# A fused diffusion layer: two retention chunks read from the projection stage's buffers, tables and gate weights loaded in the last projection block

**Profiler page.** One profiled execution on the slowest core, in us unless ns is written; L12 is line 12 of the kernel. 1 busy time (PEld: TensorE's weight loads), 2 busy tenths in 40 slices (PEclk: granted clock), 3 DMA queues, 4 the chain that ended last, 5 costly groups with the idle time before them and its releaser, 6 DMA issues.

```text
span 2447.8 us, 49359 instructions; the slowest of 8 cores (2394.7 to 2447.8 us)
## 1 busy us (share of the span) xinstructions
PE 2313.7 (95%) x15770; PEld 1307.7 (53%) x15770; DVE 1418.4 (58%) x2943; ACT 1079.7 (44%) x1656; POOL 988.0 (40%) x1582
## 2 busy tenths in 40 slices
PE   6998989898967999999999998999999999999998
PEld 2444445444545777777777774444444444444443
DVE  1367766776664455555555547667777445554452
ACT  3356656665664333333333325555555223432241
POOL 1133322332124655655555543534434334433433
PEclk9999999999987999999999999899999999999999
DMA  9988667776559343344334252993251322233113
GB/s 253 219 176 182 156 161 178 182 169 145 141 147 282 104 136 109 103 137 124 110 114 123 89 177 82 159 141 83 42 122 52 110 62 83 76 110 110 52 59 95
DMA packets 292652, 315.31 MB, mean 129 GB/s; under 512 B 112992, under 2 KB 242032, under 8 KB 290928
## 3 DMA queue, kind: packets, MB, share of 16 engines
q1 hardware_dynamic: 266816, 275.97, 39.6%
q0 software_dynamic: 25584, 36.18, 11.0%
HBM read 246.75 MB, written 114.57 MB: 148 GB/s over the span
## 4 chain that ended last, share of the span: by engine, by line
PE 81%; DVE 5%; DMA 5%; issue 4%; ACT 3%; SPq 1%; POOL 1%; DVEq 0%; ACTq 0%; POOLq 0%
PE psum_all L2020 25%; PE psum_all L2051 12%; PE psum_all L1580 9%; PE psum_all L932 7%; PE psum_all L1593 5%; PE psum_all L1643 4%; PE psum_all L1602 4%; PE psum_all L923 3%; PE psum_all L1589 2%; DVE t_hx L1102 2%; DMA t_h2b<-hx2T 2%; DVE t_T L1186 1%; PE psum_all L1014 1%; PE psum_all L466 1%; DMA t_war<-w_ada 1%
## 5 line engine op out<-in xcount | busy, mean ns | idle before, releaser
L2020 PE MATMUL psum_all<-t_h2b,t_wu 128*128 128x512 bf16 x2816 | 651.8, 397 | 2.4 <-DMA t_h2b<-hx2T 2.4
L2020 PEld LDWEIGHTS psum_all<-t_h2b,t_wu 128*128 128x128 bf16 x2816 | 285.2, 101 | 366.3 <-issue 135.1
L2072 ACT ACTIVATE t_ct<-psum_all,t_cv 128x512 f32<-128x512 f32 x352 | 273.1, 779 | 277.8 <-PE psum_all L2020 273.9
L2118 DVE SCALAR_TENSOR_TENSOR t_ct<-psum_all,t_cv,t_ct 128x512 f32<-128x512 f32 x352 | 261.5, 748 | 156.9 <-ACT t_ct L2072 155.7
L932 PE MATMUL psum_all<-t_w,t_hx 128*128 128x512 bf16 x1344 | 319.6, 382 | 19.8 <-DVE t_hx L1102 9.8
L1580 PE MATMUL psum_all<-t_hx,t_wg 128*128 128x256 bf16 x2048 | 251.2, 277 | 0.2 <-DVE t_m L1805 0.2
L2125 DVE SCALAR_TENSOR_TENSOR t_ct<-psum_all,t_cv,t_ct 128x512 f32<-128x512 f32 x352 | 246.4, 742 | 0.0
L1580 PEld LDWEIGHTS psum_all<-t_hx,t_wg 128*128 128x128 bf16 x2048 | 202.1, 99 | 32.2 <-issue 0.5
L1702 ACT ACTIVATE t_th<-psum_all 128x512 f32<-128x512 f32 x128 | 76.5, 597 | 302.1 <-PE psum_all L1580 302.1
L932 PEld LDWEIGHTS psum_all<-t_w,t_hx 128*128 128x128 bf16 x1344 | 120.8, 98 | 156.4 <-issue 28.6
L1805 DVE SCALAR_TENSOR_TENSOR t_m<-t_th,psum_all 128x512 f32<-128x512 f32 x128 | 87.8, 686 | 178.3 <-PE psum_all L1593 178.0
(11 more groups left out here) (168 smaller groups left out, 3580.2 us busy)
## 6 DMA issues: line engine op xcount, KB each, us to landing
t_xt<-x SPq DMA_DIRECT2D x61, 512.0 KB, 5.5
t_war<-w_ada SPq DMA_DIRECT2D x128, 128.0 KB, 4.1
x<-t_x SPq DMA_DIRECT2D x32, 512.0 KB, 3.9
t_h2b<-hx2T SPq DMA_DIRECT2D x16, 1024.0 KB, 11.1
t_x1b<-x SPq DMA_DIRECT2D x32, 512.0 KB, 5.5
y<-t_x SPq DMA_DIRECT2D x32, 512.0 KB, 3.6
t_hTlo<-hT_lo SPq DMA_DIRECT2D x8, 1408.0 KB, 9.8
vr<-t_vrs SPq DMA_DIRECT2D x34, 256.0 KB, 4.8
```

The costliest lines, as they stand in the source:

```text
L2020: i = w.e.matmul(banks[RB[(N2 + u) % 6]][:, 0:FB], wu[:, k, part * 1408 + fp * 128:part * 1408 + (fp + 1) * 128], h2b_r[q % 2][:, k, :], s ...
L2072: w.e.activation(ct_all[:, F % 3, part, 0:FB], banks[RB[(N2 + u) % 6]][:, 0:FB], AF.Identity, scale=cw[:, fch, 2:3], bias=cbias[:, fch:fch ...
L2118: w.e.scalar_tensor_tensor(ct[:, 1:FB + 1], pu[:, 0:FB], cw[:, fch, 1:2], ct[:, 1:FB + 1], ALU.mult, ALU.add).then_inc(S5["v_c1"].sem, 1)
```

**Old kernel.**

| what | before |
|---|---|
| runs, us | 2429.04, 2793.27, 2803.73 |
| profiled execution, its own time / span of its slowest core, us | 2449.68 / 2447.8 |
| spans of the 8 cores in it, us | 2394.7 to 2447.8 |
| TensorE matmul busy, share of span | 2313.7 us, 95% |
| VectorE / ScalarE / GpSimd busy | 58% / 44% / 40% |
| share of TensorE in the chain that ended last | 81% |
| stage 1 of the slowest core | to about 712 us |
| join of the two stages | about 710 to 795 us |
| retention chunks in steady run | from about 795 us |

**Reference program.**

```python
def _ret_scan(q, k, v, log_g, s0, strict):      # chunks of L = 128 tokens
    dmat = jnp.where(keep, jnp.exp(lg * jnp.maximum(diff, 0.0)), 0.0)
    xi, zeta = jnp.exp(lg * (pos + 1.0)), jnp.exp(lg * (L - 1.0 - pos))
    def step(state, qkv):
        scores = einsum('bhld,bhmd->bhlm', qc, kc) * dmat
        out = scores @ vc + (qc @ state) * xi
        state = g_chunk * state + einsum('bhmd,bhmv->bhdv', kc * zeta, vc)
    ...
h = modulate(rmsnorm(x)); q, k, v, rq, rk, rv, rg, ga, gb = split(h @ w_in)
o_na  = neighbourhood_attention(q, k, v)        # plus 256 context keys
o_ret = norm(retention_fwd(rq, rk, rv) + retention_bwd(rq, rk, rv)) * silu(rg)
x = x + g1 * (sigmoid(ga) * (o_na @ w_pna) + sigmoid(gb) * (o_ret @ w_pret)) @ w_out
x = x + g2 * conv_ffn(modulate(rmsnorm(x)))
return rmsnorm(x)
```

**Modification.** Chunks 0 and 1 of stage 2 (the last two token tiles of stage 1) read keys, queries and values from the SBUF buffers in which stage 1 left them, and chunk 0 its forward state too; their stores to DRAM are left out. The decay tables are computed in four parts in the last block instead of in the join, and the gate weights `wrg` (2 MB) are loaded in the last block. For room, the projection weights are seven tensors instead of one, and the first two input blocks of stage 2 have a buffer of their own. The join has 17 slots instead of 22. The attention output of the last block goes to stage 2 within SBUF. The slots of the x tiles and of two query tiles in each block are moved, and two context groups at the start change places. Loads of vectors for the MLP come at chunk 8. The core of the diff (functions for loads, tables and GpSimd follow the same pattern):

```diff
-    w1 = T("t_w1", [128, 8, 3584], BF16)
+    w1 = {kind: T("t_w1" + kind, [128, 8, 512], BF16) for kind in ("r1", "k", "v", "q", "rq", "rk", "r0")}
...
-    groups = ([("k", 8, c) for c in range(4)] + [("v", 8, 32), ("v", 8, 33)] + [("k", 0, c) for c in range(4)]
+    groups = ([("k", 8, c) for c in range(4)] + [("k", 0, c) for c in range(4)] + [("v", 8, 32), ("v", 8, 33)]
...
-        x_at[i_ if n_ == 0 else 25 + 4 * i_ if n_ == 1 else slot0(n_ - 1) + 7 * i_ + 4] = m
+        x_at[i_ if n_ == 0 else 25 + 4 * i_ if n_ == 1 else slot0(n_ - 1) + 7 * i_] = m
...
-        q_at[slot0(t // 4) + (17, 21, 26, 29)[t % 4]] = t
+        q_at[slot0(t // 4) + (17, 20, 26, 29)[t % 4]] = t
...
-    join_pe = {4: [("sc", 0)], 5: [("st", 0), ("st", 1)], 7: [("rg", 0)], 8: [("rg", 1)], 9: [("out", 0), ("out", 1)],
-               14: [("sc", 1)], 15: [("st", 2), ("st", 3)], 16: [("tr", 0)], 17: [("rg", 2)], 18: [("rg", 3)],
-               19: [("out", 2), ("out", 3)]}
+    join_pe = {2: [("sc", 0)], 3: [("st", 0), ("st", 1)], 4: [("rg", 0)], 5: [("rg", 1)], 6: [("out", 0), ("out", 1)],
+               8: [("sc", 1)], 9: [("st", 2), ("st", 3)], 10: [("tr", 0)], 11: [("rg", 2)], 12: [("rg", 3)],
+               13: [("out", 2), ("out", 3)]}
...
     def sp1_kr(w, t):
+        if t in (30, 31):
+            return
...
-            if s == NS:
-                w.wait_ge(S1["g_qk"], 64)
+            if s == slot0(7) + 14:
+                w.wait_ge(S1["p_ip"], slot0(7) + 12)
                 w.e.dma_start(out=c2[:, :], in_=cst2_d[:, 0:768]).then_inc(S2["c2_ld"].sem, 16)
+            if s == slot0(7) + 23:
+                w.wait_ge(S2["v_tab"], 16)
+                w.wait_ge(S2["a_tab"], 16)
+                w.wait_ge(S2["wb_st"], 16 * 60)
+                w.e.dma_start(out=wrg[:, :, :], in_=rows_k(wgb_d[:, 0:1024])).then_inc(S2["wrg_ld"].sem, 16)
+            if s == NS + 1:
+                w.wait_ge(S1["p_ip"], NS)
+                w.wait_ge(S1["s0_st"], 16)
+                w.e.dma_start(out=S[:, :], in_=s0_d[:, :]).then_inc(S2["s0_ld"].sem, 16)
+                w.wait_ge(hx_st[0], 16 * 5)
+                w.wait_ge(hx_st[1], 16 * 4)
+                sp2_hx(w, 0)
+                w.wait_ge(S1["sf_st"], 16 * 31)
+                w.e.dma_start(out=sfi_all[:, 1, :], in_=sf_d[30, :, :]).then_inc(sfi_ld[1].sem, 16)
...
+    def K2(j):
+        return qkr_all[:, (31 - j) % 2, 512:1024] if j < 2 else K_all[:, j % 2, :]
+
+    def V2(j, sl):
+        return vrs_all[:, (31 - j) % 2, sl] if j < 2 else V_all[:, j % 2, sl]
+
+    def q2(j):
+        return qkT_all[:, (31 - j) % 2, 0:512] if j < 2 else qT_all[:, j % 2, :]
+
+    def k2(j, sl):
+        return qkT_r[(31 - j) % 2][:, sl.start // 128 + 4, :] if j < 2 else kT_all[:, j % 2, sl]
+
+    def sf2(j, sl):
+        return Sfb[:, sl] if j == 0 else sfi_all[:, j % 2, sl]
+
+    def hx2(B):
+        return hxe[:, B, :, :] if B < 2 else hx2_all[:, B % 4, :, :]
+
+    def K2_ok(w, j):
+        if j < 2:
+            w.wait_ge(S1["g_qk"], 64 - 2 * j)
+        else:
+            w.wait_ge(K_ld[j % 2], 16 * (j // 2))
+
+    def V2_ok(w, j):
+        if j < 2:
+            w.wait_ge(S1["a_ip"], a_nth[ip_at["r1", 7, 31 - j]])
+        else:
+            w.wait_ge(V_ld[j % 2], 16 * (j // 2))
+
+    def qk2_ok(w, j):
+        if j < 2:
+            w.wait_ge(S1["a_qT"], 32 - j)
+        else:
+            w.wait_ge(qkT_ld[j % 2], 32 * (j // 2))
+
+    def sf2_ok(w, j):
+        if j == 0:
+            w.wait_ge(S1["a_sf"], 32)
+        else:
+            w.wait_ge(sfi_ld[j % 2], 16 * ((j + 1) // 2))
...
-        w.wait_ge(S1["p_ip"], NS)
         w.wait_ge(S1["p_sf"], 70)
+        for i_ in range(2):
+            w.wait_ge(kr_st[i_], 16 * 16)
+            w.wait_ge(vr_st[i_], 16 * 16)
+            w.wait_ge(qr_st[i_], 16 * 15)
+            w.wait_ge(krT_st[i_], 16 * 15)
+        sp2_kv(w, 2)
         w.wait_ge(S0["gbc_st"], 16)
-        w.wait_ge(S1["s0_st"], 16)
-        w.wait_ge(S1["sf_st"], 16 * 32)
-        for i_ in range(2):
-            w.wait_ge(hx_st[i_], 16 * (5 if i_ == 0 else 4))
-            w.wait_ge(kr_st[i_], 16 * 17)
-            w.wait_ge(vr_st[i_], 16 * 17)
-            w.wait_ge(qr_st[i_], 16 * 16)
-            w.wait_ge(krT_st[i_], 16 * 16)
-        w.e.dma_start(out=S[:, :], in_=s0_d[:, :]).then_inc(S2["s0_ld"].sem, 16)
-        sp2_kv(w, 0)
-        sp2_hx(w, 0)
-        w.wait_ge(S2["wb_st"], 16 * 60)
-        w.e.dma_start(out=wrg[:, :, :], in_=rows_k(wgb_d[:, 0:1024])).then_inc(S2["wrg_ld"].sem, 16)
-        sp2_kv(w, 1)
         w.e.dma_start(out=wg[:, :, :], in_=rows_k(wgb_d[:, 1024:3072])).then_inc(S2["wg_ld"].sem, 16)
+        sp2_hx(w, 1)
         w.e.dma_start(out=g1t[:, :], in_=gbc_d[0:1, 0:1024].broadcast_to([128, 1024])).then_inc(S2["g1_ld"].sem, 16)
-        sp2_hx(w, 1)
-        w.wait_ge(S2["v_tab"], 16)
-        w.wait_ge(S2["a_tab"], 16)
+        w.wait_ge(S1["g_qk"], 64)
         w.e.dma_start(out=wpn[:, :, :], in_=rows_k(wpnb_d[:, :])).then_inc(S2["wpn_ld"].sem, 16)
-        sp2_kv(w, 2)
         w.wait_ge(S1["v_T"], len(loc_nth))
         w.e.dma_start(out=wpr[:, :, :], in_=rows_k(wprb_d[:, :])).then_inc(S2["wpr_ld"].sem, 16)
-        sp1_oT(w, 7)
-        w.wait_ge(S1["oT_st"], 16 * 8)
+        sp2_kv(w, 3)
+        sp2_hx(w, 2)
+        w.wait_ge(S1["oT_st"], 16 * 7)
         w.wait_ge(S1["p_PV"], 2 * len(pairs))
         w.wait_ge(S1["v_on"], 64)
+        w.wait_ge(S1["a_P"], 2 * len(pairs))
         w.wait_ge(S1["a_ot"], 32)
-        w.wait_ge(S1["a_P"], 2 * len(pairs))
-        sp2_ona(w, 0)
-        sp2_kv(w, 3)
-        sp2_hx(w, 2)
+        for B in range(2):
+            w.e.dma_start(out=ona2[:, B, :, :], in_=onaT[:, :, 256 - 256 * B:512 - 256 * B]).then_inc(ona_ld[B].sem, 16)
         w.e.dma_start(out=wo[:, :, :], in_=rows_k(wob_d[:, :])).then_inc(S2["wo_ld"].sem, 16)
...
     def pe2_sc(w, j):
         pb = banks[bank2("sc", j)]
-        w.wait_ge(qkT_ld[j % 2], 32 * (j // 2 + 1))
+        qk2_ok(w, j)
         pe12_free(w, ("sc", j))
         for h in range(4):
             hs = slice(h * 128, (h + 1) * 128)
-            i = w.e.matmul(pb[:, hs], kT_all[:, j % 2, hs], qT_all[:, j % 2, hs], start=True, stop=True)
+            i = w.e.matmul(pb[:, hs], k2(j, hs), q2(j)[:, hs], start=True, stop=True)
...
-    def act2_tab(w):
+    def act2_tab(w, h):
         w.wait_ge(S2["c2_ld"], 16)
-        for h in range(4):
```

More of the change, by code:

```diff
@@ L305, in build @@
     wrg = T("t2_wrg", [128, 8, 1024], BF16)
+    xi = T("t2_xi", [128, 2, 512], BF16)
+    dmT = T("t2_dmT", [128, 4, 128], F32)
     K_all = T("t2_K", [128, 2, 512], BF16)
@@ L336, in build @@
     sttab = [smalls[:, 0:40], smalls[:, 175:215]]
-    T = region(O_WPN)
+    hxe = region(4096)("t2_hxe", [128, 2, 8, 256], BF16)
+    T = region(O_A)
     c2 = T("t2_c2", [128, 768], F32)
@@ L530, in build @@
         band_end[n_] = 2 * len(pairs)
-    NSLOT = NS + 22
+    NSLOT = NS + 17
+    TAB = slot0(7) + 17
     loc_nth = {}
@@ L731, in sp1 @@
                 sp1_xy(w, t // 2)
-            if s - 2 in o_at and o_at[s - 2] % 4 == 3:
+            if s - 2 in o_at and o_at[s - 2] % 4 == 3 and o_at[s - 2] < 31:
                 sp1_oT(w, o_at[s - 2] // 4)
@@ L823, in act1_join @@
     def act1_join(w, i):
-        if i == 3:
-            act2_tab(w)
-        if i == 4:
+        if i == 2:
             act2_cast(w, 0)
[L828 to L831, removed]
+        if i in (4, 11):
+            act2_sg(w, i // 11, 0)
+        if i in (5, 12):
+            act2_sg(w, i // 12, 1)
+        if i == 7:
+            act2_cast(w, 1)
         if i == 10:
-            act2_cast(w, 1)
-        if i == 16:
             act2_rt(w, 0)
-        if i == 20:
+        if i == 14:
             act2_cast(w, 2)
@@ L852, in act1 @@
                 act1_sf(w, s_at[s - 1] // 2)
-            if s + 2 in x_at:
+            if s < 2:
                 act1_xn(w, x_at[s + 2])
+            if s + 1 in x_at and x_at[s + 1] >= 6:
+                act1_xn(w, x_at[s + 1])
             if s == 0:
                 act1_sq(w, 5)
-            if s + 4 in x_at:
-                act1_sq(w, x_at[s + 4])
+            if s + 7 in x_at:
+                act1_sq(w, x_at[s + 7])
+            if 0 <= s - TAB < 4:
+                act2_tab(w, s - TAB)
             if s >= NS:
@@ L897, in pe1_join @@
     def pe1_join(w, i):
[L898 to L902, removed]
-            pe2_tr(w, 0)
[L904 to L909, removed]
+        if i in (2, 8):
+            pe2_sc(w, i // 8)
+        if i in (3, 9):
+            pe2_st(w, i // 9)
+        if i == 10:
+            pe2_tr(w, 0)
+        if i in (4, 11):
+            pe2_rg(w, i // 11, 0)
+        if i in (5, 12):
+            pe2_rg(w, i // 12, 1)
+        if i in (6, 13):
+            pe2_out(w, i // 13)
     def pe1_group(w, s):
@@ L920, in pe1_group @@
             ntok = 256 if n == 8 else 512
-            c0 = t * 128 + (512 if kind == "k" else 0)
             for ko in range(8):
```

(71 more changed lines are left out.)

65 lines of the change are left out of this document (26 added, 39 removed).

**Effect.** Change in run time: -1.6%.

The changed kernel took 2390.64, 2393.14 and 2396.45 us, beside 2429.04 and 2434.95 us for the kernel before: a ratio of 0.9836, 95% interval 0.98 to 0.9871, so 1.6% or about 40 us less. The profiled execution took 2390.64 us, with spans of 2372.1 to 2389.1 us.

What follows compares the result with a forecast made beforehand. Between projections and steady chunks, load waits and a half-speed clock, not TensorE, were taken as the limit. Removing 15 + 6 + 2 = 23 us gave 2429 - 23 = 2406 us, 8 times in 10 between 2384 and 2426.

Steps and rivals of the forecast that it cites:

- Waits for loads, 15.1 us: Between last projections and steady chunks: TensorE's waits for chunk 0's key tile (10.9 us) and gate weights (4.2 us) go.
- Clock, 6 us: Same stretch, 710 to 760 us: filling holes brings perhaps half of 23.0 us of half-speed TensorE work to full clock.
- short waits, 2 us: In the join: without table arithmetic and five slots shorter, it loses perhaps 2 us of short ScalarE and VectorE waits.
- Tables and weights in the last block cost nothing: Last block of stage 1: no cost in the sum; only the opposing case had projection work delayed by over 15 us.
- The x tiles' new places I put at zero: Moved slots of the x tiles: counted as 0 us in the sum.
- The start value: Whole kernel before the change: taken as 2429 us, from which the forecast gain of 23 us was subtracted.
- The rival, that 4 MB of gate weights would only move the wait: Remaining gate weights load after the last state, TensorE waits there; last-block delays exceed 15 us: about 2436 us, no chance given.

**Why the prediction was right in the join and wrong in its sum.**

The main cause of the measured outcome is the one that was forecast, and a second nearly as large was put at zero. Chunks 0 and 1 read from stage 1's buffers are worth 14.5 us: with them alone sent through DRAM again, the time from the last projection to the last gate matmul rose from 729.9 to 744.4 us. The x and q tiles' new slots, with their leads, are worth 11.6 us: with them alone put back the last projection started at 713.5 us instead of 701.9.

- **Waits for loads, 15.1 us, counted as removed.** The wait for chunk 0's keys (10.9 us in the trace before, 8.0 to 9.5 us on its cores 0 to 3) went, and the chunks' source alone gave 14.5 us, so the term had the right cause and nearly the right size. What the 4.2 us for the gate weights were worth is not shown: no wait for them returned when weights and tables were both late again, but the load then left 1.4 us behind the start of the last projection, not 15.4 us as before, and landed just as a 7.2 us wait for the tables ended. The weights are also not loaded "a block earlier": the load leaves 13.7 us ahead of the last projection.
- **Clock, 6 us, and short waits, 2 us.** All 23.0 us of work were counted as half-speed, but only 4.49 + 5.24 + 4.50 = 14.2 us of them lie in windows at 0.50, the others in windows at 0.67 and 0.84; the same working (half of it saved at full clock, for half of the work) gives 14.2 / 4, about 3.6 us. The join as a whole gained 749.0 - 729.9 = 19.1 us where 23 were forecast. Undone one at a time, its parts give 14.5 us (chunks), 6.8 us (tables and weights) and 3.4 us (slots). These add up to 24.7, more than 19.1; that each removes some of the same idle time would explain it, and is not shown. The clock was not tested apart and is inside the 19.1: on core 7, windows at 0.50 fell from three of five to one of five between 710 and 760 us.
- **Tables and weights in the last block cost nothing.** This was left out of the sum and was wrong: from the last group of query projections to the last projection the kernel after takes 48.5 us, before 44.2; with tables and weights late again it takes 45.2. Of the 6.8 us in the join 3.3 are paid there, so the whole move is worth about 3.5 us.
- **"The x tiles' new places I put at zero."** This is the step that failed: the term was given no value and no reason, and it measured 11.6 us, or 12.9 and 15.2 us beside two kernels with the same first stage that ran on the same chip. The trace before shows what could have been seen: on core 2, from 190 to 640 us, TensorE waits 11.5 us for exponentials, 8.6 us for the values' evacuation, both on ScalarE, and 7.6 us for VectorE's evacuation of x tiles, each a small wait that returns. These waits nearly vanish when the x and q work is moved, and return (11.4, 8.6 and 7.6 us) when it alone is put back. In the five longest waits for exponentials, 1.67 or 1.68 us each, ScalarE squares an x tile for 1.06 us just ahead of the exponential, behind two other pieces of work, the copy of a query tile and the cast of the forward state. The Trainium skill says in TensorE: Matmul & The Clock Gate, in the table of specifications above the first section, that the queues of ScalarE and VectorE are strict first in, first out. The trace agrees: in one of these waits the scores for the exponential were computed at 360.35 us, and it starts at 363.53 us, behind the squares that began at 362.48 us.
- **The start value.** 2429 - 23 took 2429.04 us as the starting point. The profile before had cores 0 to 3 at 2411.1 us or less and the others up to 2447.8 us. From cores 0 to 3 the change brought 22.0 us; the runs show about 40. The 18 us between them are not in any stretch that the change touches. Cores 4 to 7 took 23 to 35 us more than the mean of cores 0 to 3 in a stretch of unchanged code, and the slowest of eight cores is set beside the slowest of four; but the runs of 2429.04 and 2434.95 us have no trace, and what makes up the 18 us stays open. The chip matters as well: in later runs the kernel before took 2408.42 to 2430.88 us on one chip and 2424.74 to 2446.16 us on another, with a mean span of a core of 2403.2 and 2415.5 us. On the first of these the changed kernel with only the old join slots had a ratio of 0.9899, a gain nearer 1% than 1.6%.
- **The rival, that 4 MB of gate weights would only move the wait.** It didn't happen. On core 7 all loads together hold TensorE for 1.1 us in the join, though the DMA share is 0.90 and 1.01 from 710 to 730 us.
- **The total.** The three runs lie in the range of 2384 to 2426 us, but the gain was under-forecast, 23 us against 40. That the traced 22 us are so near to 23 is luck. They are, between marks: first attention +0.7, to the last group of query projections -7.6, last block +4.3, join -19.1, rest +1.7 (938.8 to 940.5 us), together -20.0 on the mean core. The -7.6 is the x slots' gain of 12.9 us (504.1 with the old slots, 491.2 with the new) less 5.3 us (498.8 before, 504.1 with everything but the slots), which is little more than the 4 us by which kernels with the same code differ there. So the join gave less than forecast, the last block cost what was not counted, and the slots that stood at zero made up for both.

The change also left a gain behind. With ScalarE and GpSimd again working on the x tiles by their old leads (how many slots ahead), and the tiles in their new places, the last projection started at 686.3 us, and the kernel took 2376.49 to 2385.62 us. With the new leads the sync queue stands 84.7 us instead of 69.3 before x loads, and VectorE waits 28.4 us for loads of `w_ada` instead of 9.7 us. That the first brings about the second is argued, not shown.

**What to carry to other kernels.**

Read the small waits that return in every block as a group: three kinds, none over 1.8 us, made up 11.5 + 8.6 + 7.6 = 27.7 us here. Moving the work that caused them was worth 11.6 us, since other waits came in their place, and that is nearly as much as the one striking wait gave. When a stage reads what the stage before has just made, take the first tiles from its buffers; the round trip through DRAM cost 14.5 us where the two stages meet. When an engine's work on a buffer is moved by one slot, look at the load queue that waits for this buffer, and at everything behind it in that queue.

**What the runs showed of the hardware.**

The chain of waits led through a load of 15.23 us before and of 10.23 us after, and TensorE waited 4.2 us for the first and 0.7 us for the second: a long load in the chain is no measure of its cost. With all decay tables computed in one place, TensorE stood once for 7.2 us until VectorE was through them; with the tables in four parts in the last block, and the gate weights' load there too, the block was 3.3 us longer. The kernel before took 2408.42 to 2430.88 us on one chip (median 2415.21) and 2424.74 to 2446.16 us on another (median 2432.07), a difference as large as any part of the change. Parts were compared by marks in the traces, and the traces do not all come from one chip: the 14.5, 6.8 and 3.4 us of the join rest on a column that differs by 1.7 us between the cores of the kernel after, while the last projection's start differs by up to 19 us between them.
